# The tail of a hybrid streaming encoder step: block order, a square in halves, a root's table fetched ahead

### Which function is being tuned?

```python
x = x + _moe(_rmsnorm(x, norm_ffn), w_router, b_router, w_gate_up, b_gate_up, w_down, b_down)
x = x + jax.nn.sigmoid(_rmsnorm(x, norm_ple) @ w_ple_gate) * (pe @ w_ple)
y_prompt = _rmsnorm(yp, norm_final)
y_sample = _rmsnorm(ys, norm_final)

def _rmsnorm(x, g):
    return x * lax.rsqrt(jnp.mean(x * x, axis=-1, keepdims=True) + EPS) * g
```

### What does the change do?

The tail is reordered. Block 0 is combined first, then the sample; block 0 is turned, then block 1 is combined. The gate's first half of block 0 comes before the other blocks are turned, its second half after. The gate then goes over block 0, the sample, block 1, and so do the steps behind it and the stores. PSUM banks are changed to match. For block 1 the square of the new rows is taken in two halves of 512 columns, a root of an unused value stands behind its last sigmoid, and the last scaling is split over ScalarE and VectorE. A vector `ss_half` and three semaphores (`last_sq`, `last_var`, `last_root`) are added.

```diff
-        T3_BANK = (6, 7, 0, 1, 2, 3)
+        LAST_BANK = (0, 1, 2, 3, 6, 7)
+        T3_BANK = (4, 5, 0, 1, 2, 3)
         PG_BANK = (4, 5, 6, 7, 0, 1)
+        GATE_ORDER = (0, 2, 1)
...
-            for b in range(NB):
-                sp.wait_ge(S[f"y_ready{b}"], 1)
+            for b in GATE_ORDER:
+                sp.wait_ge(S[f"y_ready{b}"], 2 if b == 1 else 1)
                 dst = outs["yp"][0, b * P:(b + 1) * P, :] if b < 2 else outs["ys"][0]
...
-            for i in range(6):
-                b, n = i // 2, i % 2
-                if b < 2:
-                    t = mm(ps[:, i, :], gw[:, b * P:(b + 1) * P], ybuf[:, n * W:(n + 1) * W], start=True, stop=True)
-                else:
-                    for q in range(4):
-                        t = mm(ps[q * DEC:(q + 1) * DEC, i, 0:P], gw[:, SEQ:T],
-                               ybuf[:, n * W + q * P:n * W + (q + 1) * P], start=True, stop=True,
-                               tile_position=(0, q * DEC))
-                t.then_inc(S["comb_mm"], 1)
-
-            for b in range(NB):
+
+            def last_combine(b):
+                for n in range(2):
+                    bank = LAST_BANK[2 * b + n]
+                    if b < 2:
+                        t = mm(ps[:, bank, :], gw[:, b * P:(b + 1) * P], ybuf[:, n * W:(n + 1) * W],
+                               start=True, stop=True)
+                    else:
+                        for q in range(4):
+                            t = mm(ps[q * DEC:(q + 1) * DEC, bank, 0:P], gw[:, SEQ:T],
+                                   ybuf[:, n * W + q * P:n * W + (q + 1) * P], start=True, stop=True,
+                                   tile_position=(0, q * DEC))
+                    t.then_inc(S["comb_mm"], 1)
+
+            def turn_last(b):
                 n = ROWS[b]
                 if b < 2:
                     pe.wait_ge(S["comb_add"], steps * 5 + (2, 6)[b])
@@ -873,13 +879,25 @@
                            X2[0:n, b, c * P:(c + 1) * P], cs(C_ID, n, n))
                     if c % 4 == 3:
                         t.then_inc(S["x3t_mm"], 1)
-            for b in range(NB):
-                pe.wait_ge(S["h3_ready"], 2 * b + 2)
+
+            def gate_block(b, n):
...
-            def gate_rows(b):
-
-                for n in range(2):
-                    act.wait_ge(S["pg_mm"], 2 * b + n + 1)
-                    bank = PG_BANK[2 * b + n]
-                    if b < 2:
-                        ins = fn(sg[:, b, n * W:(n + 1) * W], ps[:, bank, :], ACT.Sigmoid, scale=rstd[:, b:b + 1])
-                    else:
-                        for q in range(4):
-                            rows = slice(q * DEC, (q + 1) * DEC)
-                            ins = fn(sg[0:DEC, b, n * W + q * P:n * W + (q + 1) * P], ps[rows, bank, 0:P],
-                                     ACT.Sigmoid, scale=rs4[rows, 0:1])
-                    ins.then_inc(S["pg_sig"], 1)
-
-            def square_last(b):
-                act.wait_ge(S["x4_ready"], 2 * b + 2)
-                square(3, b, junk3)
+            def gate_rows(b, n):
+
+                act.wait_ge(S["pg_mm"], 2 * GATE_ORDER.index(b) + n + 1)
+                bank = PG_BANK[2 * b + n]
+                if b < 2:
+                    ins = fn(sg[:, b, n * W:(n + 1) * W], ps[:, bank, :], ACT.Sigmoid, scale=rstd[:, b:b + 1])
+                else:
+                    for q in range(4):
+                        rows = slice(q * DEC, (q + 1) * DEC)
+                        ins = fn(sg[0:DEC, b, n * W + q * P:n * W + (q + 1) * P], ps[rows, bank, 0:P],
+                                 ACT.Sigmoid, scale=rs4[rows, 0:1])
+                ins.then_inc(S["pg_sig"], 1)
+
+            def square_last(x, total, at, k):
+
+                act.wait_ge(S["x4_ready"], at)
+                if k:
+                    act.wait_ge(S["last_sq"], k)
+                else:
+                    act.wait_ge(S["sq"], NB * 3)
+                fn(junk3[:, 0:x.shape[1]], x, ACT.Square, accum_out=total).then_inc(S["last_sq"], 1)
+
+            def root_last(b, k):
+                act.wait_ge(S["last_var"], k)
+                fn(rstd[:, b:b + 1], rstd[:, b:b + 1], ACT.Sqrt).then_inc(S["last_root"], 1)
 
             act.wait_ge(S["rs4_ready"], 1)
-            gate_rows(0)
-            square_last(0)
-            root(3, 0)
-            gate_rows(1)
-            square_last(1)
-            gate_rows(2)
-            square_last(2)
-            root(3, 1)
-            root(3, 2)
-
+            gate_rows(0, 0)
+            gate_rows(0, 1)
+            square_last(X2[:, 0, :], ss[:, 0:1], 2, 0)
+            root_last(0, 1)
+            gate_rows(2, 0)
+            gate_rows(2, 1)
+            square_last(X2[:, 2, :], ss[:, 2:3], 4, 1)
+            root_last(2, 2)
+            gate_rows(1, 0)
+            square_last(X2[:, 1, 0:W], ss[:, 1:2], 5, 2)
+            gate_rows(1, 1)
+
+            fn(lb_m[:, 0:1], lb_m[:, 0:1], ACT.Sqrt)
+            square_last(X2[:, 1, W:D], ss_half, 6, 3)
+            root_last(1, 3)
             act.wait_ge(S["last_rstd"], 1)
-            act.wait_ge(S["y_scaled"], 2)
-            fn(sg[:, 1, :], sg[:, 1, :], ACT.Copy, scale=rstd[:, 1:2]).then_inc(S["y_ready1"], 1)
+            act.wait_ge(S["y_scaled"], 4)
+            fn(sg[:, 1, W:D], sg[:, 1, W:D], ACT.Copy, scale=rstd[:, 1:2]).then_inc(S["y_ready1"], 1)
...
-            for i in range(6):
-                b, n = i // 2, i % 2
-                x = X2[0:ROWS[b], b, n * 512:(n + 1) * 512]
-                dve.wait_ge(S["comb_mm"], steps * 5 + (i + 1))
-                if b < 2:
-                    ins = V.tensor_tensor(x, ps[:, i, :], x, ALU.add)
-                else:
-                    link(V.tensor_tensor(ps[:, i, 0:P], ps[:, i, 0:P], xdec[:, n * P:(n + 1) * P], ALU.add))
-                    for q in range(4):
-                        y = x[:, q * P:(q + 1) * P]
-                        ins = V.tensor_tensor(y, ps[q * DEC:(q + 1) * DEC, i, 0:P], y, ALU.add)
-                ins.then_inc(S["comb_add"], 1)
-
-
-            for b in range(NB):
-                columns_with_gain(h3T, b, "x3t_mm", "h3_ready", T3_BANK, R_PLE)
+
+            def add_last(b):
+                for n in range(2):
+                    bank = LAST_BANK[2 * b + n]
+                    x = X2[0:ROWS[b], b, n * 512:(n + 1) * 512]
+                    dve.wait_ge(S["comb_mm"], steps * 5 + ((1, 5, 3)[b] + n))
+                    if b < 2:
+                        ins = V.tensor_tensor(x, ps[:, bank, :], x, ALU.add)
+                    else:
+                        link(V.tensor_tensor(ps[:, bank, 0:P], ps[:, bank, 0:P], xdec[:, n * P:(n + 1) * P], ALU.add))
+                        for q in range(4):
+                            y = x[:, q * P:(q + 1) * P]
+                            ins = V.tensor_tensor(y, ps[q * DEC:(q + 1) * DEC, bank, 0:P], y, ALU.add)
+                    ins.then_inc(S["comb_add"], 1)
+
+            add_last(0)
+            columns_with_gain(h3T, 0, "x3t_mm", "h3_ready", T3_BANK, R_PLE)
+            add_last(1)
+            add_last(2)
+            for b in range(NB):
                 mean(2, b)
             for b in range(NB):
                 invert(2, b)
             for q in range(4):
                 ins = V.tensor_copy(rs4[q * DEC:(q + 1) * DEC, :], rstd[0:DEC, 2:3])
             ins.then_inc(S["rs4_ready"], 1)
-            for b in range(NB):
+            for b in (1, 2):
+                columns_with_gain(h3T, b, "x3t_mm", "h3_ready", T3_BANK, R_PLE)
+
+            def gate_times(b, n, at):
+
+                rows, cols = slice(0, ROWS[b]), slice(n * 512, (n + 1) * 512)
+                dve.wait_ge(S["pg_sig"], at)
+                link(V.tensor_tensor(sg[rows, b, cols], sg[rows, b, cols], ple3[rows, b, cols], ALU.mult))
+                V.tensor_tensor(X2[rows, b, cols], X2[rows, b, cols], sg[rows, b, cols], ALU.add
+                                ).then_inc(S["x4_ready"], 1)
+
+            def final_gain(b, cols, at):
+
                 rows = slice(0, ROWS[b])
+                dve.wait_ge(S["x4_ready"], at)
+                V.tensor_tensor(sg[rows, b, cols], X2[rows, b, cols], nfin[rows, cols], ALU.mult
+                                ).then_inc(S["y_scaled"], 1)
+
+            whole, halves = slice(0, D), (slice(0, W), slice(W, D))
+            for k, b in enumerate(GATE_ORDER[0:2]):
                 for n in range(2):
-                    cols = slice(n * 512, (n + 1) * 512)
-                    dve.wait_ge(S["pg_sig"], 2 * b + n + 1)
-                    link(V.tensor_tensor(sg[rows, b, cols], sg[rows, b, cols], ple3[rows, b, cols], ALU.mult))
-                    V.tensor_tensor(X2[rows, b, cols], X2[rows, b, cols], sg[rows, b, cols], ALU.add
-                                    ).then_inc(S["x4_ready"], 1)
-
-                if b == 0:
+                    gate_times(b, n, 2 * k + n + 1)
+                if k == 0:
                     dve.wait_ge(S["nfin_in"], 16)
```

(84 more changed lines are left out.)

### Where does the old version spend its time?

How to read it: one execution, slowest core, us unless ns; L and a number is a source line. 1 busy time by engine, 2 the same in 40 slices (tenths; PEclk the granted TensorE clock), 3 DMA queues, 4 the chain that set the end, 5 groups by cost and what they waited for, 6 DMA issues and landing times.

```text
span 1213.5 us, 14641 instructions
## 1 busy us (share of the span) xinstructions
PE 1127.4 (93%) x5871; PEld 465.3 (38%) x5871; DVE 387.2 (32%) x838; ACT 233.0 (19%) x370; POOL 39.5 (3%) x23
## 2 busy tenths in 40 slices
PE   5999999799999999999989898989898999999976
PEld 4775655433333333333323232323232333333333
DVE  4558975631213122121212121303030312122134
ACT  3531113511120211111111112020202111101024
POOL 3350000100000000000000000000000000000000
PEclk9999979799999999999999999999999999999988
DMA  9913132599999999999999999999999999999921
GB/s 279 376 38 139 50 116 80 202 362 429 428 426 430 429 427 429 427 430 428 429 429 426 429 428 429 429 427 429 427 430 429 427 429 427 430 429 428 419 102 39
DMA packets 44012, 430.77 MB, mean 355 GB/s; under 512 B 4837, under 2 KB 8885, under 8 KB 19311
## 3 DMA queue, kind: packets, MB, share of 16 engines
q1 hardware_dynamic: 40696, 428.83, 84.9%
q10 hardware_dynamic: 3287, 1.54, 0.5%
HBM read 428.53 MB, written 1.83 MB: 355 GB/s over the span
## 4 chain that ended last, share of the span: by engine, by line
PE 60%; DMA 30%; DVE 7%; ACT 2%; issue 1%; SPq 0%; ACTq 0%; DVEq 0%
PE ps L788 28%; DMA ring<-in_w_gate_up 26%; PE ps L807 6%; PE ps L479 5%; PE ps L748 5%; PE ps L489 5%; PE ps L713 4%; DVE arena L113 4%; DMA ring<-in_w_down 3%; PE ps L723 1%; PE ps L513 1%; PE ps L715 1%; PE ps L797 1%; PE ps L859 1%; DVE arena L1365 1%
## 5 line engine op out<-in xcount | busy, mean ns | idle before, releaser
L788 PE MATMUL ps<-ring,arena 128*64 128x512 f32 x1536 | 349.7, 598 | 12.8 <-DMA ring<-in_w_gate_up 12.8
L807 PE MATMUL ps<-ring,arena 128*64 128x512 f32 x768 | 173.9, 597 | 20.3 <-ACT arena L1099 10.8
L788 PEld LDWEIGHTS ps<-ring,arena 128*64 128x64 f32 x1536 | 102.5, 136 | 222.4 <-issue 196.2
L788 PE MATMUL ps<-arena 128*64 128x512 f32 x512 | 116.8, 598 | 1.9 <-DMA arena<-in_w_gate_up 1.9
L1689 DVE TENSOR_TENSOR acc<-ps,acc 128x512 f32<-128x512 f32 x64 | 44.3, 692 | 208.7 <-PE ps L748 208.7
L807 PEld LDWEIGHTS ps<-ring,arena 128*64 128x64 f32 x768 | 52.1, 136 | 124.4 <-issue 91.0
L1575 DVE CAST arena<-cst 96x128 bf16 (+1 forms) x17 | 3.8, 222 | 267.8 <-PE ps L788 267.8
L489 PE MATMUL ps<-ring,arena 128*128 128x512 f32 x192 | 86.3, 607 | 1.1 <-DVE arena L1467 1.1
L1099 ACT COPY arena<-ps 128x512 f32<-128x512 f32 x32 | 18.7, 586 | 328.4 <-PE ps L797 328.4
L807 PE MATMUL ps<-arena 128*64 128x512 f32 x256 | 58.3, 597 | 8.2 <-DMA arena<-in_w_down 5.7
L479 PE MATMUL ps<-arena,ring 128*128 128x288 f32 x256 | 64.2, 409 | 0.4 <-DVE arena L1244 0.4
(11 more groups left out here) (267 smaller groups left out, 849.9 us busy)
## 6 DMA issues: line engine op xcount, KB each, us to landing
ring<-in_w_gate_up SPq DMA_DIRECT2D x96, 2048.0 KB, 32.4
ring<-in_w_down SPq DMA_DIRECT2D x48, 2048.0 KB, 33.5
arena<-in_w_gate_up SPq DMA_DIRECT2D x32, 2048.0 KB, 33.0
arena<-in_w_down SPq DMA_DIRECT2D x16, 2048.0 KB, 32.9
ring<-in_w_in SPq DMA_DIRECT2D x5, 2048.0 KB, 19.9
ring<-in_w_out SPq DMA_DIRECT2D x2, 2048.0 KB, 15.7
ring<-in_w_ple_gate SPq DMA_DIRECT2D x2, 2048.0 KB, 33.5
ring<-in_w_in SPq DMA_DIRECT2D x2, 1024.0 KB, 12.7
```

The lines of the kernel that those rows point to most:

```text
L788: t = mm(ps[h * 64:h * 64 + 64, G + 2 * e + g, :], xT[:, 2 * kk + c, e * 64:e * 64 + 64], w[:, c, lo:lo + 512], start=False, stop=(kk == 3 ...
L807: t = mm(ps[n * 64:n * 64 + 64, PP + e, :], hidT[:, 4 * e + c, half * 64:half * 64 + 64], w[:, c, n * 512:(n + 1) * 512], start=(half == 0 ...
```

### How long did it take before?

| | before |
|---|---|
| time, median of 3 runs | 1213.12 us (1211.67 to 1214.11) |
| profiled execution, its own time | 1215.39 us |
| its span in the profile | 1213.5 us |
| TensorE (PE) busy | 1127.4 us, 93% |
| VectorE (DVE) busy | 387.2 us, 32% |
| ScalarE (ACT) busy | 233.0 us, 19% |
| mean granted TensorE clock | 0.98 |

### What did the forecast say?

TensorE, then element-wise steps, bound the tail: gates start 3.8 us earlier, the last matmul is at 1199.8, and 4.2 of steps end near 1204.0, 5.9 earlier. 1213.1 - 5.9 = 1207.2 us, range 1204.8 to 1209.9.

### What happened to the run time?

| | before | after |
|---|---|---|
| time, median of 7 runs | 1214.11 us (1211.67 to 1217.43) | 1208.38 us (1207.55 to 1209.58) |
| profiled execution, its own time | 1215.39 us | 1208.31 us |
| its span | 1213.5 us | 1206.5 us |
| first combining matmul to end of the last scaling | 51.3 us | 45.2 us |

The account below looks back on a forecast made before the run.

Parts of the forecast that it names:

- The gates start earlier: Start of the tail's gate products: first gate group near 1166.7 us, 3.8 earlier, after only the combining and block 0's turning.
- the turnings that now lie among the gate groups: Tail on TensorE: the other turning, 1.70 us, now lies between gate groups, putting the last matmul at 1199.8.
- The chain behind the gates: Element-wise steps after the last gate matmul: 4.2 us together, ending near 1204.0, 5.9 earlier than the old chain.
- the table load hidden under the product and the sum: Last chain behind the gates: the root's table load lies under product and sum, within the 4.2 us total.
- The way to the other side: First gate group: clock kept low, 6.93 us longer, about 1214.1 us; given little chance, slower overall 0.03.
- The last store: End of the kernel, behind the last scaling: the store's few microseconds stay as before.
- no weights streaming behind the expert loop: Tail behind the expert loop: no weights stream any more; TensorE bounds it, then a chain of element-wise steps.

### Why was the prediction right?

The forecast was 1207.2 us, 5.9 less, with a range of 1204.8 to 1209.9; 1208.38 us was measured, 5.7 less by medians, and 6.9 by the ratio of 0.9943 (interval 0.9930 to 0.9955). Of the 1.2 us between the two times 1.0 lies in the time before: the forecast started from 1213.12, and with four more runs its median is 1214.11. The main cause is the one forecast: in the tail, a chain of TensorE's gate products and then of short steps, TensorE's pause was filled and the last chain shortened. Between the first combining matmul and the end of the last scaling the traces show 51.29 us before and 45.22 after, 6.07 less: 2.34 from the filled pause and 3.73 from the end.

**The gates start earlier, and give part of it back.** Forecast: 3.8 earlier, less 1.7 for the turnings that now lie among the gate groups. Measured by the chain of waits: 11.89 us behind the first combining matmul before, 7.87 after, so 4.02 earlier; the turnings among the groups take 1.48 and the groups 27.88 against 27.68. That leaves 2.34, where the forecast had 2.1. With the front of the change alone (combining, turning and block 0's gate groups in the new order, the gate order of the other blocks and the steps behind the gates as before) the tail took 48.5 us, 2.8 less than before, of which some 0.3 is a clock that rose earlier.

**Why the front pays.** With the turnings of block 1 and the sample put back ahead of the first gate group, and nothing else changed, the kernel took 1216.68 us against 1217.24 before (ratio 0.9999, 0.9989 to 1.0009), although the new steps behind the gates still stood in it. In its trace TensorE waits 3.75 us for VectorE's sums of the sample, and soon after it starts again the granted clock falls to 0.50. The tail took 51.4 us, 6.2 more than with the whole change: 3.5 for the gates' later start (the turnings set against it) and 2.7 for gates at the lower clock. With the same steps behind the gates and the whole old front it took 47.7 us, once the clock's differences are taken out. Evicting block 0 first is only the means, and by itself a loss; the gain is the gate group that fills the wait.

**The chain behind the gates is shorter.** Forecast: 4.2 us in place of 11.7, the table load hidden under the product and the sum. Measured: 4.36 (1199.05 to 1203.41) in place of 11.72. The sample's 3.63 us of gates now lie ahead of block 1's last group instead of beside its chain, so the back gains 11.72 - 3.63 - 4.36 = 3.73. With the back of the change alone (the gates over block 0, the sample, block 1, and the new steps behind them) the tail took 49.4 and 46.7 us in two traces, 47.7 in both once the clock's differences are taken out, 3.6 less than before. Its parts: without the early fetch of the root's table the end is 1.08 us longer, with the square whole as well 1.45, so the halves bring 0.37; the scaling in halves takes 0.72 instead of 1.15, 0.43. The rest, 1.85, is the order (the sample ahead of block 1). No run had it alone, but the chain before shows it: behind block 1's square (to 1201.53) stood the sample's sigmoids, product, sum and square (to 1207.01), 5.48 us, and in their place now stand 3.63 us of gates. The two sides add up, by this reading 2.34 + 3.73 = 6.07, and by the kernels that had one side alone, with the clock's differences taken out, 2.5 and 3.6.

The Trainium skill, page "ScalarE: Activation LUTs", section "What ACT_TABLE_LOAD costs", gives about 1283 ns for a table load and about 1380 ns more for a drain, 2.66 us in all for a switch. The load agrees with the rows here (1.28). The drain does not show: without the early fetch the root starts 0.01 us behind the load (1199.13 + 1.28, then 1200.42), and taking the fetch away cost 1.08, the load less the variance beside it. By the page's sum, 2.66 less the 0.2 under the variance, it would have cost some 2.5 (an estimate); the measurement decides.

**The clock.** The way to the other side was a clock that stays low through the first gate group, 6.9 us. It did not come: 0.50 until block 0 was being turned, 1.00 from 1164, ahead of the first gate matmul. Where a pause was put back, the clock did fall behind it, at a smaller price: block 0's gates took 2.7 longer. The Trainium skill's page "TensorE: Matmul & The Clock Gate", in Part 1 (The HAM clock gate), calls the throttled state the default that activity releases. The traces here agree at the loop's end, 0.50 behind the pause of about 4 us and 1.00 once TensorE had worked on.

**What was mis-sized.** The turnings among the gate groups took 1.48 us where 1.7 was reckoned. The last store was said to keep its few microseconds. From the end of the last scaling to the end of the span it is 3.6 us with the old steps behind the gates (before, and with the front alone) and 3.0 to 3.1 in all six traces with the new ones, 0.5 less. With the old steps SyncE issues two stores behind the last scaling, block 1's and the sample's, and the second issue ends 0.84 us after it (1210.74 before); with the new ones the sample's is long out, and the one issue ends 0.37 to 0.38 after it (1203.78 after the change). That is the 0.5. With 6.07 and 0.5, the tail accounts for 6.6 of the 7.0 us between the two profiled spans; the other 0.4 is the end of the expert loop, which differs by up to 7 us between traces.

**What was misread.** The forecast had no weights streaming behind the expert loop. The DMA engines still moved 261 GB/s between 1157 and 1162 us, and the second half of the gate's weights landed at about 1161. It cost nothing: the first gate group began at 1166.06 straight behind the combining.

### What carries over to other kernels?

In a tail of several blocks the matmul engine can stand idle where all blocks pass a stage before the first one enters the next. Find the wait in the list of TensorE's waits, and put a matmul group that is already fed into it; a new order that leaves the wait open can be worse than the old one (here 3.75 us of waiting in place of 2.15). Let the block with the longest chain of short steps not wait behind another block's, and move what can run early (a table load, half of a sum of squares) under the steps ahead of it. When the steps are a tenth of a per cent each, compare the stretch between two events of the traces, not the device time, and look at the granted clock in that stretch before a difference is called the edit's.

### What did the runs show of the hardware?

The clock fell after short pauses, and not always. Behind the pause of about 4 us at the loop's end it fell in every trace, but at a different moment: within the pause in five traces, those before and after the change among them, and only after TensorE had worked on for a microsecond or so in three others, where the combining took up to 1.2 us less (2.60 instead of 3.77 for block 0's). Behind the pause of 2.15 us in the old front it fell in one of three traces, at a cost of 1.7 us; behind 3.75 us, in the one trace there is, at a cost of 2.7 in the gates. So a pause on the chain can cost more than its own length.

A table load on ScalarE took 1.28 us in each of these traces, and where nothing else held the next step, it began 0.01 to 0.02 us behind the load. A root of an unused value, put behind the last sigmoid, brought the load under VectorE's product and sum and took 1.08 us off the chain.
